# A ring of six gathered rows beside three weight slots, in place of eight rows and two slots

**Trace summary.** One profiled execution on the slowest core, in us unless ns is written; L12 is line 12 of the kernel. 1 busy time (PEld: TensorE's weight loads), 2 busy tenths in 40 slices (PEclk: granted clock), 3 DMA queues, 4 the chain that ended last, 5 costly groups with the idle time before them and its releaser, 6 DMA issues. The chain is left out here.

```text
span 1871.6 us, 16275 instructions
## 1 busy us (share of the span) xinstructions
PE 1446.3 (77%) x4942; PEld 803.9 (43%) x4942; DVE 1342.4 (72%) x2936; ACT 525.0 (28%) x1424; POOL 649.9 (35%) x516
## 2 busy tenths in 40 slices
PE   8978846987977897697868798768779678676654
PEld 7766534544534453443333353444335344322211
DVE  2544368788886877686677786677678688888777
ACT  3211013332322221251251321142135133232321
POOL 0000032444453423343343333334325334544452
PEclk9999868999998898798987899979889788888977
DMA  5340298999999999999999999999999999999995
GB/s 200 121 160 21 74 390 367 365 387 420 394 411 421 388 425 423 423 401 423 426 408 422 375 422 426 422 405 402 424 424 395 418 375 421 420 409 419 414 423 246
DMA packets 86950, 688.16 MB, mean 368 GB/s; under 512 B 9664, under 2 KB 9920, under 8 KB 12624
## 3 DMA queue, kind: packets, MB, share of 16 engines
q0 software_dynamic: 73728, 536.90, 70.0%
q1 hardware_dynamic: 13136, 150.21, 19.4%
HBM read 686.03 MB, written 1.05 MB: 367 GB/s over the span
## 5 line engine op out<-in xcount | busy, mean ns | idle before, releaser
L718 POOL DMA_INDIRECT ring<-peer_uv,idx x512 | 649.7, 1269 | 1193.1 <-PE banks L1025 494.6
L1618 DVE CUSTOM_DVE_ANT_0 ring<-ring,x_rows 128x1024 f32<-128x1024 f32 x512 | 614.1, 1222 | 266.5 <-DMA ring<-peer_uv,idx 262.5
L1025 PE MATMUL banks<-ring,diag 128*128 128x512 f32 x1236 | 653.4, 677 | 184.9 <-ACT diag L1219 182.4
L1025 PEld LDWEIGHTS banks<-ring,diag 128*128 128x128 f32 x1236 | 253.5, 216 | 528.7 <-issue 268.8
L910 PE MATMUL banks<-wbuf,xT 128*128 128x512 f32 x576 | 284.4, 651 | 66.8 <-DMA wbuf<-shared_w_kv 34.3
L1631 DVE SCALAR_TENSOR_TENSOR acc<-ring,wts,acc 128x1024 f32<-128x1024 f32 x199 | 255.1, 1282 | 10.8 <-ACT wts L1208 3.1
L1203 ACT ACTIVATE gel<-dots 128x2 f32<-128x2 f32 x256 | 51.7, 202 | 658.8 <-DVE dots L1618 658.4
L910 PEld LDWEIGHTS banks<-wbuf,xT 128*128 128x128 f32 x576 | 118.2, 210 | 218.5 <-issue 142.9
L741 PE MATMUL banks<-xT,wbuf 128*128 128x128 f32 (+1 forms) x1344 | 198.6, 310 | 6.7 <-DMA wbuf<-peer_w_query 5.3
L741 PEld LDWEIGHTS banks<-xT,wbuf 128*128 128x128 f32 x1344 | 186.2, 195 | 26.8 <-issue 10.5
L1051 ACT ACTIVATE arena<-banks 128x512 f32<-128x512 f32 (+2 forms) x128 | 74.7, 598 | 290.8 <-PE banks L910 185.9
(11 more groups left out here) (145 smaller groups left out, 969.1 us busy)
## 6 DMA issues: line engine op xcount, KB each, us to landing
wbuf<-shared_w_kv SPq DMA_DIRECT2D x24, 2048.0 KB, 12.2
wbuf<-peer_w_query SPq DMA_DIRECT2D x15, 2048.0 KB, 13.6
wbuf<-attn_w_q SPq DMA_DIRECT2D x12, 2048.0 KB, 11.8
wbuf<-dn_w_in SPq DMA_DIRECT2D x8, 2048.0 KB, 8.3
ring<-peer_uv,idx POOLq DMA_INDIRECT x512, 11.7
wbuf<-attn_w_out SPq DMA_DIRECT2D x4, 2048.0 KB, 12.1
ring<-dn_w_out SPq DMA_DIRECT2D x2, 2048.0 KB, 14.9
sub_keys_t<-peer_sub_keys SPq DMA_DIRECT2D x16, 256.0 KB, 7.7
```

The source lines that it names most:

```text
L718: eng.indirect_dma_start(row(q), None, uv_tab[g // 2], bass.IndirectOffsetOnAxis(ap=idx[:, at:at + 1], axis=0))\
L1025: ins = eng.matmul(banks[:, c * SLICE:(c + 1) * SLICE], lhsT=diag[:, at:at + P], rhs=row(q)[:, D + c * SLICE:D + (c + 1) * SLICE], start=f ...
L1618: eng.tensor_tensor_reduce(up, up, xtile(g % 2), 1.0, 0.0, ALU.mult, ALU.add, dots[:, k:k + 1]).then_inc(dotted, 1)
```

**Starting point.**

| | us |
|---|---|
| median of 3 runs | 1875.01 (1873.75 to 1876.62) |
| profiled execution, its own time | 1873.4 |
| its span in the trace | 1871.6 |
| TensorE busy with products | 1446.3 (77%) |
| VectorE busy | 1342.4 (72%) |
| GpSimd busy (issue of gathers) | 649.9 (35%) |
| ScalarE busy | 525.0 (28%) |
| moved by DMA | 688.16 MB, mean 368 GB/s |

**Computes.**

```python
def peer_ffn(x, w_query, sub_keys, u_tab, v_tab):
    def block(xb):                                   # 128 tokens
        qh = (xb @ w_query).reshape(t_blk, PEER_HEADS, 2, PEER_QDIM // 2)
        sc = jnp.einsum('thcd,hckd->thck', qh, sub_keys)
        ...                                          # top 16 of 16 x 16 sums of the two halves
        u = jnp.take(u_tab, idx, axis=0)
        act = jax.nn.gelu(jnp.einsum('thkd,td->thk', u, xb), approximate=False)
        vsel = jnp.take(v_tab, idx, axis=0)
        return jnp.einsum('thk,thkd->td', gate * act, vsel)
```

**Change tried.** The ring has six rows. Behind the opening, weight slices go round three slots; in the opening they go round two. Ring and slots are one tensor of the size of both together, and the third slot lies where the ring rows six and seven lay. The first load of the third slot waits until ScalarE has read the last of the convolution results, which lay in this memory during the opening. Slices that lay in ring rows 0 to 3 keep their addresses.

```diff
@@ -26,14 +26,15 @@
 NEG = -1e30
 LEVELS = 7
 RSQRT_BITS = float(0x5f3759df)
-RING = 8
+RING = 6
 ROW = 2 * D
 PAIRS = TOPK // 2
 BATCHES = HEADS * PAIRS
 DIAGS = 3
-WSLOTS = 2
-
-IN_RING = {("mix", 0, 0, 0): 2, ("mix", 0, 0, 1): 3, ("query", 0, 0): 3}
+WSLOTS = 3
+OPENING_SLOTS = 2
+
+IN_RING = {("mix", 0, 0, 0): 3, ("mix", 0, 0, 1): 4, ("query", 0, 0): 4}
 SLICE = 512
 
 
@@ -426,8 +427,7 @@
         def sem(name):
             return ctx.enter_context(nc.semaphore(name))
 
-        ring = sb("ring", RING * ROW)
-        wbuf = sb("wbuf", WSLOTS * KB * SLICE)
+        ring = sb("ring", RING * ROW + WSLOTS * KB * SLICE)
         x = sb("x_rows", TILES * D)
         xT = sb("xT", KB * SEQ)
         skb = sb("sub_keys_t", SLICE)
@@ -564,19 +564,21 @@
 
 
         slot_of, held, turn = {}, {}, 0
-        for st in all_steps():
+        in_opening = len(opening_steps())
+        for at, st in enumerate(all_steps()):
             for key in step_weights(*st):
                 slot = IN_RING.get(key)
                 if slot is None:
-                    slot, turn = turn % WSLOTS, turn + 1
+                    slots = OPENING_SLOTS if at < in_opening else WSLOTS
+                    slot, turn = (turn % slots if at < in_opening else (turn + 2) % slots), turn + 1
                 earlier = held.setdefault(slot, [])
                 slot_of[key] = (slot, len(earlier), earlier[-1] if earlier else None)
                 earlier.append(key)
 
         def weight_slot(slot):
             n = KB * SLICE
-            return ring[:, (slot - WSLOTS) * n:(slot - WSLOTS + 1) * n] if slot >= WSLOTS \
-                else wbuf[:, slot * n:(slot + 1) * n]
+            first = (slot - WSLOTS) * n if slot >= WSLOTS else RING * ROW + (slot + 1) % WSLOTS * n
+            return ring[:, first:first + n]
 
         def weights(*key):
             return weight_slot(slot_of[key][0]).rearrange("p (k n) -> p k n", k=KB)
@@ -676,6 +678,8 @@
                 if earlier:
 
                     eng.wait_ge(*ps.full(*last_reader(earlier)))
+                elif at == OPENING_SLOTS:
+                    eng.wait_ge(sil_out, 2 * 12)
                 eng.dma_start(weight_slot(at), view(key)).then_inc(w_land[at], 16)
 
             def load_sub_keys(g, n):
```

**Effect.** New time over old: 1.109, so slower.

| | before | after |
|---|---|---|
| median | 1874.38 us (4 runs) | 2076.59 us (2074.65 to 2077.70, 4 runs) |
| ratio | | 1.109, 95% interval 1.1071 to 1.1110 |
| span of the profiled execution | 1871.6 us | 2075.9 us |
| bytes moved, mean rate | 688.16 MB, 368 GB/s | 688.16 MB, 331 GB/s |

The account below looks back on a forecast made before the run. The prediction took the kernel as bound by its gathers on busy DMA engines. The shorter ring adds 110 us, the third slot's 20 us gain is offset by long vector steps, the opening stays: 1985 us, range 1905 to 2070 us.

Parts of the forecast that it names:

- The step that names the bound: From the first gather to the end, gathers bound the kernel: DMA engines busy nine tenths or more in nearly every slice.
- The term of the ring: In the four gather groups, rounds of six rows instead of eight cost 49 + 38 + 23 = 110 us.
- the guess of the landing: Median landing of gathers falls from 10.2, 15.5, 11.4 us to 7.0, 9.5, 7.5 us (first tile, attention, near end).
- the rest of the lap: Issue and holding of a ring row, 11.9, 12.1 and 8.6 us (first tile, attention, near end), stay untouched.
- The term of the third slot: In weight stages, earlier loads win perhaps 20 us of 66.8 us TensorE idle; long vector steps cost about as much.
- The rival named in the prediction: Gather landing falls to its minimum at unchanged byte rate; half of 66.8 us is won: 1842 us; chance of faster 0.08.

**Why the prediction had the direction and missed the size.**

**Main cause, shown.** The forecast was 1985 us with 2070 us as its upper end, and the kernel took 2076.6 us. It became 202 us slower mainly because a ring of six rows has too few gathers under way: 2.7 to 2.9 on average, where eight rows had 3.7 to 4.3. With the ring alone cut from eight rows to six, and two weight slots kept, the kernel took 2047.0 us, 9.3% more (175 us). A ring row is occupied for a lap of latencies: about 23 us in the attention groups with six rows (10.3 us from issue to landing, 12.7 us until its memory is issued again), and only six rows move in one lap. With seven rows and two slots the time was 1935.6 us. Where VectorE's additions were moved ahead of its wait for the next pair, so that rows came free earlier, the six-row kernel gained 70 us and the eight-row kernel nothing: that tells a bound by the lap from a bound by the rate.

**The step that names the bound was half right.** The prediction called the engines that move the data busy nearly all the time, and took a row's round (issue, landing, product, addition, release) as what a shorter ring would stretch. The four groups of 128 gathers lengthened by 52, 49, 56 and 46 us, the sum of the loss, while the opening stayed. Each row of these groups is issued later because its memory is released later, as forecast. What the prediction did not see is that with eight rows the transfers ran at their rate and with six they do not.

**The term of the ring was mis-sized: 110 us forecast, 175 us measured.** It took the lap apart into the median landing and a fixed rest, and guessed the new landing. By group, for the ring alone:

| | interval more, forecast | measured | us, forecast | us, measured |
|---|---|---|---|---|
| first group | 0.38 | 0.37 | 49 | 48 |
| two attention groups | 0.15 | 0.32 | 38 | 81 |
| last group | 0.18 | 0.34 | 23 | 44 |

In the last group the guess of the landing was the error: 7.5 us were forecast, 8.5 us came (11.3 us before), and 1 us in six is 0.17 us a row, 22 us in all. In the attention groups two errors met. The forecast used a median of 15.5 us in one window, where the mean over the groups was 14.2 us, so it let 6.0 us of landing fall away (to 9.5 us); in fact 3.9 us did (to 10.3 us), which is 0.35 us a row more. And it took the rest of the lap (12.1 us) as untouched by the change, where it fell from 13.9 to 12.7 us, because a landed row waits less for its product; that gives 0.2 us a row back. In the first group the same two errors cancel: the landing fell by 1.9 us where 3.2 were forecast, the rest fell by 2.0 us where nothing was, and the agreement of 49 and 48 us is luck. A lap is a sum, so it has to be made of means, and each of its parts can move.

**Why the landing did not fall to its minimum.** The least landing was 5.2 to 5.6 us in every version, but a gather seldom flies alone. In the last group after the change 67 of 128 gathers were issued with two others under way, and these took 8.1 us on average; 49 with three others under way took 8.9 us. With fewer under way the rate is lower too: about 360 GB/s with two gathers under way in that group, 367 with three and 390 with four. Before, four or more were under way 85% of the last group, after it 18%. The number alone is not the whole: three under way moved about 405 GB/s before the change. The Trainium skill (DMA: Bandwidth & Descriptors, section Bandwidth) gives 341 GB/s for a load of 1 MB and 425 GB/s for one of 16 MB, on a single core. The trace agrees with its direction: gathers of 1 MB moved 413 GB/s over the last group with 4.3 of them under way on average, and 363 GB/s with 2.9.

**The busy share hid this.** "Busy nine tenths or more" was read as full. The last group had a share of 1.00 at 413 GB/s before and 0.94 at 363 GB/s after: 6% less share and 12% less traffic. Cut into 40 slices, the share behind the opening shows nines for both kernels, but for one eight before and six eights and two sevens after. The Trainium skill (Perfetto Trace Analysis, section Identifying the Most-Contended Engine) says to judge the DMA by its utilization of HBM rather than by occupancy, since with 16 engines occupancy misleads; the two numbers above bear this out.

**The term of the third slot was put at nothing on balance and cost some 30 us.** The forecast was a gain of 20 us from earlier loads, with about as much against it for long vector steps. The gain had the wrong sign. The slot did cut TensorE's idle time ahead of its products with weight slices (66.8 us before, 57.9 us with six rows and two slots, 38.9 us after the change), but none of this came out at the end, and the slot cost some 30 us: 1.109 of the time before against 1.093 without it. Either error alone, 65 us of the ring or 30 us of the slot, would have left the sum below 2070 us; together they passed it. The loads of two slices then fell together more often (two or more under way in 15 to 17% of the attention groups, 11% with two slots), and 22 gathers landed later than 18 us after issue, where none did with six rows and two slots. With all three slots and addresses kept but each load held back to the time that it has with two slots, the kernel took 2054.0 us; with the loads as early as one at a time allows, 2044.4 us. So it is the time of the loads that costs, and not where slots and rows lie in memory. That the cost comes from loads falling together is the likely reading and not fully shown. In both of these kernels TensorE also waited for attention slices again (52 and 40 us; 56 us with two slots, none in the change), and with one load at a time the mean landing in the first attention group was no shorter than in the change (10.8 and 10.6 us); only the longest was, 19.1 us in place of 26.3. The Trainium skill (DMA: Bandwidth & Descriptors, section Issuing engines are not separate DMA queues) says that transfers issued by different engines run on the same 16 DMA engines and interleave. The trace agrees: in the first attention group after the change a gather issued with no load in flight took 8.4 us on average, with one in flight 13.0 us, with two 17.4 us.

**The rival named in the prediction fell.** It had the landing go to its minimum at an unchanged rate of bytes, for 1842 us. The rate fell from 413 to 363 GB/s in the last group, where only one weight slice is loaded.

**What stays open.** The clock granted to TensorE was lower after the change (0.79 in place of 0.86 in the last group, and its addition products took 784 ns in place of 728). From landing to the end of the addition a row was held 8.5 us there after, 8.6 us before, so this hardly entered the lap; it was not tested by itself. Why three gathers under way moved less after the change than before, and by which path the earlier loads cost their 30 us, stays open too. A third slot beside eight rows was not tried.

**What to carry to other kernels.**

Price the depth of a ring by its lap: mean time from issue to landing, plus mean time until the memory is issued again, divided by the number of rows, and with the landing taken at the number of transfers that will still be under way, not at its minimum. The time that a landed row waits can fall with the landing, so price it too. Where the engines that move data are "busy" all the time, look at the GB/s beside it and at how many transfers overlap before calling it full: here a shorter hold gained nothing with eight rows, the first row less cost 64 us and the second 111 us. Here a prefetch buffer paid for with such rows bought nothing, and it cost some 30 us, most likely by letting loads fall together; shortening the hold of a row bought 70 us with six rows.

**What the runs showed of the hardware.**

- The rate that gathers of 1 MB reach rises with how many are under way, and the busy share of the DMA engines hardly shows it: about 360, 367 and 390 GB/s with two, three and four in the last group after the change, at a share of 0.94 overall. Before the change, at a share of 1.00, it was about 405 with three, 415 with four and 420 with five.
- A shorter hold came back as longer landings where the transfers were at their rate: with eight rows, in the first attention group, 3.4 us less from product to end of addition came back as 2.9 us more landing, and the time did not change (ratio 0.9993).
- Weight loads of 2 MB delay a gather of 1 MB: in the first attention group after the change it took 8.4 us on average with no load in flight at its issue, 13.0 us with one and 17.4 us with two.
